# Unread TensorE products put ahead of the modulation sums' turn and of three products of the first gate and up pair of a transformer block

## The diff under test

A helper `idle` issues `count` f32 products of `ones` and the identity, 128 columns each, into a PSUM bank that nobody reads before it is started anew. It is called with 52 products after the first four groups of row turns and ahead of the wait for `acc1`, and with 12, 14 and 14 products ahead of gate and up products 4, 8 and 10. There the waits for the bank now stand ahead of these, and the waits for the operands (`h2_lo`, `x_lo`) behind.

```diff
+IDLE_AT = {4: 12, 8: 14, 10: 14}
...
+            def idle(bank, count):
+
+                for _ in range(count):
+                    pe.matmul(PS[:, bank, 0:P], ones[:], ident[:], start=True, stop=True)
+
...
             turn_x(0, 0)
+            idle(3, 52)
             pe.wait_ge(acc1_ok, KT)
...
                 if m < 4:
                     pe.wait_ge(x1_ok, 2 * TT - 3 + m)
+                if m >= N_SLOT:
+                    i0, mat0, form0 = SEQ_FF[m - N_SLOT]
+                    pe.wait_ge(copied[mat0], 4 * i0 + COPIES[form0])
+                    pe.wait_ge(combined[mat0], 8 * i0 + COMBINED[form0])
+                if m in IDLE_AT:
+                    idle(m % N_SLOT, IDLE_AT[m])
                 if m == 4:
                     pe.wait_ge(h2_lo, 2 * TT)
                 if m == 6:
                     pe.wait_ge(h2_act, 2 * TT)
                 if i == 0 and form in ("1", "6", "7"):
                     pe.wait_ge(x_lo, ("1", "6", "7").index(form) + 1)
-                if m >= N_SLOT:
-                    i0, mat0, form0 = SEQ_FF[m - N_SLOT]
-                    pe.wait_ge(copied[mat0], 4 * i0 + COPIES[form0])
-                    pe.wait_ge(combined[mat0], 8 * i0 + COMBINED[form0])
                 pe.wait_ge(ws_ready, m + 1)
```

## The program it belongs to

```python
def swiglu(h, w_gate, w_up, w_down):
    return (jax.nn.silu(h @ w_gate) * (h @ w_up)) @ w_down

    c_act = jax.nn.silu(c)
    mod = c_act @ ada_w[l] + ada_b[l]
    sh1, sc1, g1, sh2, sc2, g2 = jnp.split(mod, N_MOD, axis=-1)
    h = modulate(rms_norm(x, norm_attn_g[l]), sh1, sc1)
    x = x + g1[:, None, :] * hybrid_mixer(h, ...)
    h = modulate(rms_norm(x, norm_ffn_g[l]), sh2, sc2)
    x = x + g2[:, None, :] * swiglu(h, w_gate[l], w_up[l], w_down[l])
    return rms_norm(x, final_norm_g)
```

## Baseline

| what | value |
|---|---|
| median of 3 runs (lowest, highest) | 1432.63 us (1429.3, 1433.83) |
| the profiled execution: its time, its span | 1430.35 us, 1428.6 us |
| mean granted TensorE clock over the span | 0.986 |
| PE busy | 1349.9 us (94%) |
| DVE, ACT, POOL busy | 1006.2, 688.7, 816.3 us |
| share of the chain that ended last, PE | 74% |
| 781.40 to 785.00 us: 9 PE products start, granted clock | 0.53 |
| 785.00 to 794.00 us: 41 PE products touched, granted clock | 1.00 |
| waits of PE from 1195 us to the end | 3.0, 1.3 and 1.1 us |

### Its profile

How to read it: one execution, slowest core, us unless ns; L and a number is a source line. 1 busy time by engine, 2 the same in 40 slices (tenths; PEclk the granted TensorE clock), 3 DMA queues, 4 the chain that set the end, 5 groups by cost and what they waited for, 6 DMA issues and landing times.

```text
span 1428.6 us, 20205 instructions
## 1 busy us (share of the span) xinstructions
PE 1349.9 (94%) x7003; PEld 1150.3 (81%) x7003; DVE 1006.2 (70%) x1600; ACT 688.7 (48%) x1368; POOL 816.3 (57%) x537
## 2 busy tenths in 40 slices
PE   1899989999999999999999899999999999999997
PEld 0888778888788999888887688888888888788775
DVE  5753879999476788997555855556666665578698
ACT  4623455562465777666335443443333334454545
POOL 2241303324245443570005998999888985799785
PEclk9999999999998999999999999999999999999999
DMA  9121212343433777341411233332333324998864
GB/s 377 59 81 53 89 52 89 104 150 104 118 72 88 233 197 222 118 148 32 176 45 45 59 111 111 111 111 89 103 111 111 111 97 136 357 401 268 301 217 160
DMA packets 126286, 200.59 MB, mean 140 GB/s; under 512 B 10637, under 2 KB 60997, under 8 KB 125162
## 3 DMA queue, kind: packets, MB, share of 16 engines
q1 hardware_dynamic: 126186, 199.30, 42.2%
HBM read 156.99 MB, written 42.27 MB: 139 GB/s over the span
## 4 chain that ended last, share of the span: by engine, by line
PE 74%; DVE 12%; POOL 5%; issue 4%; ACT 2%; DMA 1%; SPq 1%; ACTq 0%; DVEq 0%; POOLq 0%
PE PS L2015 19%; PE PS L2017 19%; PE PS L2016 19%; PE PS L2192 7%; PE PS L2158 4%; POOL rawb L951 3%; PE PS L2175 2%; POOL BS L958 2%; DVE AS L1886 2%; PE PS L2177 1%; DVE LP L1674 1%; PE PS L2180 1%; DVE acc L1378 1%; DVE PS L1938 1%; DMA rawa<-gu_scratch 1%
## 5 line engine op out<-in xcount | busy, mean ns | idle before, releaser
L939 POOL TENSOR_TENSOR WS<-WSf,WS 128x512 fp32r<-128x512 f32 x110 | 171.3, 1564 | 0.7 <-ACT WS L1197 0.7
L1197 ACT CAST WS<-WSf 128x512 fp32r<-128x512 f32 x110 | 68.4, 622 | 208.4 <-POOL WSf L929 207.5
L929 POOL TENSOR_TENSOR WSf<-rawg 128x512 f32<-128x512 f32 x55 | 77.3, 1405 | 143.9 <-PE PS L2017 142.8
L2192 PE MATMUL PS<-Vn,PT 128*128 128x64 f32 x1152 | 144.1, 271 | 0.1
L2192 PEld LDWEIGHTS PS<-Vn,PT 128*128 128x128 f32 x1152 | 140.5, 194 | 0.9 <-ACT PT L1123 0.4
L2015 PE MATMUL PS<-yh,WS 128*128 128x512 f32 x352 | 138.0, 392 | 2.9 <-DVE yl L1806 2.9
L2016 PE MATMUL PS<-yl,WS 128*128 128x512 f32 x352 | 137.5, 391 | 0.0
L2017 PE MATMUL PS<-yh,WS 128*128 128x512 f32 x352 | 137.4, 390 | 0.0
L2015 PE MATMUL PS<-BS,AS 128*128 128x512 f32 x308 | 120.4, 391 | 5.6 <-DVE x1s L1970 3.0
L1128 ACT ACTIVATE LP<-LP,nmin 128x128 f32<-128x128 f32 (+7 forms) x128 | 99.7, 779 | 44.1 <-DVE nmin L1674 43.7
L2017 PE MATMUL PS<-BS,AS 128*128 128x512 f32 x308 | 119.9, 389 | 0.0
(11 more groups left out here) (322 smaller groups left out, 3719.7 us busy)
## 6 DMA issues: line engine op xcount, KB each, us to landing
rawb<-in_w_down_dram SPq DMA_DIRECT2D x132, 256.0 KB, 5.2
rawa<-gu_scratch SPq DMA_DIRECT2D x77, 256.0 KB, 5.2
gu_scratch<-GS SPq DMA_DIRECT2D x55, 256.0 KB, 4.9
raw<-in_w_in_dram SPq DMA_DIRECT2D x24, 512.0 KB, 4.0
rawg<-in_w_gate_dram SPq DMA_DIRECT2D x22, 512.0 KB, 4.3
rawu<-in_w_up_dram SPq DMA_DIRECT2D x22, 512.0 KB, 4.2
ada<-in_ada_w_dram SPq DMA_DIRECT2D x8, 1024.0 KB, 9.8
qk_scratch<-stage SPq DMA_DIRECT2D x32, 256.0 KB, 2.1
```

What stands on the lines that cost most here:

```text
L929: pool.tensor_tensor(WSf[m % N_SLOT][:], left(i, mat, a), left(i, mat, b), ALU.add if sign > 0 else ALU.subtract).then_inc(ws_sum, 1)
L939: pool.tensor_tensor(lo, WSf[m % N_SLOT][:] if b else left(i, mat, a), hi.bitcast(F32), ALU.subtract).then_inc(ws_ready, 1)
L2192: last = pe.matmul(PS[:, 6 + hd % 2, t * DH:(t + 1) * DH], PT[:, u % 2, j * P:(j + 1) * P], Vn[(hd // 4) % 2][:, j, cols], start=j == 0, s ...
```

## Measured

New time over old: 1.0022, so close to no change.

| kernel | median of 20 runs | lowest, highest | span of the profiled execution |
|---|---|---|---|
| before | 1432.61 us | 1428.2, 1435.67 | 1428.6 us |
| after | 1435.78 us | 1430.76, 1439.58 | 1432.5 us |

The ratio is 1.0022 with a 95% interval of 1.0012 to 1.0032: about 3.2 us slower.

A forecast was written before the change was run, and what follows sets the result against it. TensorE, busy for 94% of the span, was taken to bound the kernel. 1.8 us off at the start and 3.2 us on ahead of product 10, some absorbed, gave about 1 us slower: 1433.5 us, range 1429.3 to 1437.

The forecast's parts named there:

- The step itself: First gate and up pair, ahead of product 10: no wait there, so 14 unread products add 3.1 to 3.5 us.
- The price of one product: TensorE, all unread products: one of 128 columns takes 0.22 to 0.25 us, from 0.125 us for 64 columns.
- The calls ahead of products 4 and 8: First gate and up pair: clock kept, some 1.6 us off ahead of product 4, but neither call counts in the time.
- The step that missed: Gate and up product 8: the unread products ahead of it keep the clock, as ahead of product 4.
- the 1.8 us off for the start: First row turns: 52 products about fit the 12.4 us wait, turns then run at full clock; 1.8 us off the kernel.
- What the down stage swallows: Down stage: TensorE's waits, 5.4 us in all, may absorb part of the time added ahead of product 10.
- The strongest way to the other side: Warm clock through the whole first stage takes 4 us off, down-stage waits swallow 3.2 us: 1428 us; over 0.3% faster: 0.14.

## Afterwards

### Why the kernel became slower, and where the prediction was right and wrong

The forecast was about 1 us more, 1433.5 us (1429.3 to 1437), with the 52 unread products at the start (in TensorE's wait for the modulation sums) worth 1.8 us less and the 14 ahead of product 10 worth 3.2 us more. Measured were 1435.78 us against 1432.61, ratio 1.0022 (1.0012 to 1.0032): about 3.2 us slower, within the range and inside 0.3%, but with a size that is the cost alone and not the sum. The range was wide enough to hold either; that it holds the result is no merit of the sum.

**The main cause is the 14 unread products ahead of product 10 of the first gate and up pair.** They stand where TensorE waited for nothing: product 9 waits for XL 1 (the second of the three operands XL that VectorE makes one after another for products 8, 9 and 10), VectorE makes XL 2 in the 3.3 us after it, and product 9 lasts 4.4 us. From product 9's start to the second pair TensorE took 15.27 us before, 18.45 us after, 15.29 us with the change but without these 14, and 28.22 us with 56 there and none anywhere else. Of the 3.9 us between the profiled executions before and after, 3.2 lie in this stretch; the others add up to 0.7 us. From there to the first down product every kernel took 380.79 or 380.80 us, so TensorE does not give the addition back. With the 56 alone the kernel took 1445.43 us against 1431.99, ratio 1.0091 (1.006 to 1.0123): 13.4 us more, of which the trace puts 12.95 us between product 9 and the second pair. With the 14 ahead of product 10 left out the kernel took 1433.02 us, ratio 1.0007 (0.9989 to 1.0024); that time alone would not tell, the trace does.

The step itself held: 14 products were put at 3.1 to 3.5 us and the stretch grew by 3.2. **The price of one product was luck.** The forecast took 0.125 us for an f32 product of 64 columns (144.1 us over 1152 records) and doubled it for 128 columns. But an f32 product leaves two records: the kernel issues these products 36 times for each of 16 heads, 576 in all, so the 1152 records make one product of 64 columns cost 0.250 us of busy time. And a product of 128 columns does not cost double that: it was measured at 0.222 us. The two errors cancel.

**The calls ahead of products 4 and 8 give nothing, as forecast, but one of them did not even keep the clock.** Product 4 did run at full clock, and products 4 to 7 took about 1.5 us less. But product 8 waits for XL 0 and product 9 for XL 1, which VectorE finishes by a chain of its own. Product 0 to product 9 took 38.87 us before, 39.16 us with both calls and 39.10 us with neither in the kernel that had the start's call alone. The step that missed: the clock was to be kept ahead of product 8 as well. A wait of 1.86 us was left behind the 14 products, and 1.2 us into product 8 the granted clock fell (0.51 over the 3.4 us that follow). Product 8 took 4.48 us, against 4.60 before, while with the start's call alone, behind 3.49 us of idle TensorE and no unread product, it ran at full clock and took 3.01 us. So unread products in the wait did not decide product 8's clock; what did is not shown. It cost nothing, since product 9's wait follows.

**The step that failed is the 1.8 us off for the start.** Locally it was right: 52 products lasted 12.08 us in a wait of 12.7, the turn of the sums fell from 3.68 to 1.97 us, and the first tile started 1.73 us sooner behind the turn. The forecast carried that to the end. It was gone by product 0: from the first tile to product 0 the kernel before took 718.94 us and the kernel after 721.74. The loss lies where TensorE computes index scores and VectorE searches thresholds. There the same 119 VectorE instructions took 56.05 us instead of 52.41, and nearly all of what they took above their shortest times (6.3 us after, 2.7 before) lies in those that ran together with GpSimd's splitting of weights: a VectorE operation on one column took 1.37 us instead of 0.16, and ended when GpSimd's 2.52 us operation did. The Trainium skill, page "SBUF — State Buffer", section "SBUF: two separate sides", says that VectorE and GpSimd share one pair of ports as an exclusive lock, held for the whole instruction, which a VectorE operation with two inputs in SBUF needs when GpSimd's reads SBUF. The trace agrees: the short operation, which has two inputs, does not slow down in proportion, it lasts until the other one ends.

How many such meetings a run has is not settled by the start's call: with it the stretch took 68.26, 67.39 and 68.22 us, without it 64.84, 64.59 and 69.83 us. The last one is the longest of all, with no call at the start. In time, the start's call alone came to 1434.61 us against 1431.99, ratio 1.0014 (0.9995 to 1.0033), and the change without it to 1436.8, ratio 1.0032 (1.0014 to 1.0049), while the whole change had 1.0022. The first of these rules out 1.8 us off (a ratio of 0.9987), but makes the start's call anything from a gain of 0.7 us to a cost of 4.7; the second pair would make it a gain of about 1 us, with intervals that overlap. Beyond not being 1.8 us its worth stays open. That this stretch moves by up to 5.2 us between traces, with VectorE's operations behind GpSimd's, is read from the traces; no run took GpSimd's work away from there to test it.

**What the down stage swallows** was forecast as "part of this". TensorE's waits there fell from 5.4 to 4.4 us, and from the first down product to the end the kernel took 226.40 us against 227.20 before, 0.8 us less. But with 56 unread products that stretch took 228.48 us, and with the start's call alone, where nothing stood ahead of product 10, 228.28. And with all of the change but the products ahead of product 10 it was 226.89 us. It does not shrink with the addition, so this step of the forecast did not hold.

The strongest way to the other side, 4 us off from full clock through the first stage and a down stage that swallows the rest, did not come: the granted clock was at half again from 42.3 to 45.7 us, behind 2.96 us in which TensorE was idle after the turn of the sums, and the down stage took nothing back.

### What to carry to other kernels

Unread products on the engine that bounds the kernel are free only inside a wait, so take the place from the trace by the number of the product, not by the number of the operand that it needs: here the third product that reads XH found its operand ready, and the unread products ahead of it were paid in full. A faster piece ahead of a wait is worth nothing unless it feeds what ends that wait; follow the chain of the releaser before adding up the gains. A gain of 2 us early in a long kernel has to be followed past the next stage in which VectorE and GpSimd work side by side, as that stage alone moved by up to 5.2 us from trace to trace. Before a count of records prices one instruction, check how many records one instruction leaves.

### What the runs showed of the hardware that was not expected

- An f32 product of 128x128 by 128 columns leaves two records, 0.112 us apart, and is issued every 0.222 us at full clock (12.42 us over 56). One of 64 columns leaves two records too, most often 0.112 us apart as well, and took 0.250 us of busy time in the kernel before (144.1 us over 576): half the columns did not make it cheaper.
- How long TensorE was idle did not by itself tell whether the clock would fall. In the kernel after it fell to half 1.2 us into product 8, behind 3.29 us of unread products and then 1.86 us of idle. It stayed at full through product 4 behind 0.28 us. In the kernel before, idle times of 2.94, 3.37 and 3.22 us were followed by half clock at 781.4, 798.4 and 805.3 us. But with the start's call alone, and with the 56 alone, product 8 ran at full clock to its end behind 3.49 and 3.51 us.
- A VectorE operation on 128x1 elements took up to 2.35 us (in the kernel with the start's call alone) where its usual time is 0.16 us, when it met an operation of GpSimd on 128x1024.
